# Forgetting attention: the decay as six more contraction rows of the score matmul, in place of scaled values

## The diff under test

G, which is minus F up to the order of sums, is multiplied by 8 (the exp scales the scores by 0.125) and split on GpSimd into three bf16 parts whose sum is G to about 24 bits. A buffer of rows (FOXROWS) holds, per token, for each query head 64 normed channels, the three parts and three ones, and for each key head 64 channels, three times minus one and the three parts. The transposes turn 70 columns of it at a time: each head's queries and keys now lie on partitions 0 to 69 of their own tiles (FOX_Q, FOX_K), where before the two heads lay on partitions 0 to 63 and 64 to 127 of one tile. Transposes of the keys become a job of their own ("L"), one step after the job "K", which keeps the queries. The decay factors, their exp and the scaled copies VP are gone; v is held in bf16 and is read by the value matmuls as it is.

```diff
@@ tiles
-        Vf = [xf(8192 + 4160 * i, 2080)... for i in range(2)]
-        decay = xf(29312, 1024).rearrange("p (w a t c) -> p w t a c", w=4, a=2, t=NT)
+        FOXROWS = [xb(27264 + 1152 * i, 1152).rearrange("p (t n c) -> p t n c", t=4, n=4) for i in range(2)]
+        GPARTS = xb(29568, 384).rearrange("p (t h c) -> p t h c", t=NT, h=8)
+        GREST = xf(29952, 128).rearrange("p (t h) -> p t h", t=NT)
-        VP = [R16[...] ...]
+        FOX_Q = [xb(4096 * i, 4096).rearrange("p (a s) -> p a s", a=2) for i in range(2)]
+        FOX_K = [v.rearrange("p (a s) -> p a s", a=2) for v in (R16[:, 0:4096], xb(8192, 4096))]
+        Vf = [v.rearrange("p (t a c) -> p t a c", t=NT, a=2) for v in (R16[:, 4096:6176], xb(12288, 2080))]
@@ step_jobs
             jobs += [("K", u, g) for u, g in K_AT[kind].get(n, [])]
+            jobs += [("L", u, g) for u, g in K_AT[kind].get(n - 1, []) if u >= 4]
@@ gain_pool, u >= 4
-                e.wait_ge(*k_tp.at(li, pu, pg))
+                e.wait_ge(*(l_tp if pu >= 4 else k_tp).at(li, pu, pg))
+                e.tensor_copy(rows[:, :, 0:2, 64:67], GPARTS[:, 4 * g:4 * g + 4, 2 * (u - 4):2 * (u - 4) + 2, :])
+                e.tensor_copy(rows[:, :, 2:4, 67:70], GPARTS[:, 4 * g:4 * g + 4, 2 * (u - 4):2 * (u - 4) + 2, :])
                 for t in range(0, 4, 2):
-                    ins = e.tensor_tensor(out...[:, t:t + 2], raw...[:, t:t + 2], qkg[1]..., ALU.mult)
+                    ins = e.tensor_tensor(rows[:, t:t + 2, :, 0:64], raw...[:, t:t + 2], qkg[1]..., ALU.mult)
@@ once a layer
-        def decay_of(e, li): ...          # VectorE: 8 subtractions, one min; ScalarE: one exp of 1024
-        def decay_v_pool(e, li, u, q):
-            for T in (2 * q, 2 * q + 1):
-                n = 2 * T + 2
-                for a in range(0, n, 4):
-                    b = min(n, a + 4)
-                    ins = e.tensor_tensor(VP[T % 4][:, a:b], Vf[u % 2][:, a:b], decay[...]..., ALU.mult)
+        def forget_parts_pool(e, li):     # memsets of the ones, then
+            e.tensor_scalar(GREST, Gc[:], 8.0, None, ALU.mult)
+            e.tensor_copy(GPARTS[:, :, :, 0], GREST)
+            e.tensor_tensor(GREST, GREST, GPARTS[:, :, :, 0], ALU.subtract)
+            e.tensor_copy(GPARTS[:, :, :, 1], GREST)
+            e.tensor_tensor(GREST, GREST, GPARTS[:, :, :, 1], ALU.subtract)
+            e.tensor_copy(GPARTS[:, :, :, 2], GREST)
@@ qk_pe, u >= 4, and the new job
-                    ins = e.transpose(bk[:, ...], normed_rows(u, g)[:, ...128 columns...], ident_b[:])
+                    ins = e.transpose(bk[0:70, ...], FOXROWS[g % 2][:, tl, a, 0:70], ident_b[:])
+        def fox_k_pe(e, li, u, g):
+            bk = pbb(job_bank(li, "L", u, g))
+            job_bank_free(e, li, "L", u, g)
+            for tl in range(4):
+                for a in range(2):
+                    ins = e.transpose(bk[0:70, ...], FOXROWS[g % 2][:, tl, 2 + a, 0:70], ident_b[:])
+            ins.then_inc(*l_tp.up(li, u, g))
@@ VectorE
+                e.tensor_copy(FOX_Q[u % 2][0:70, :, g * 512:(g + 1) * 512], bk[0:70])
+        def fox_k_dve(e, li, u, g):
+            e.wait_ge(*l_tp.at(li, u, g))
+            e.tensor_copy(FOX_K[u % 2][0:70, :, g * 512:(g + 1) * 512], bk[0:70]).then_inc(*l_copy.up(li, u, g))
@@ score_pe, u >= 4
-                e.wait_ge(*k_copy.at(li, u, T))
+                e.wait_ge(*l_copy.at(li, u, T))
-                    pa = slice(a * 64, (a + 1) * 64)
-                    ins = e.matmul(pb[b0 + a][:, c0:512], qk[pa, 1, tsl(kb)], qk[pa, 0, q * 512 + c0:(q + 1) * 512], start=True, stop=(jd < 0))
+                    ins = e.matmul(pb[b0 + a][:, c0:512], FOX_K[u % 2][0:70, a, tsl(kb)], FOX_Q[u % 2][0:70, a, q * 512 + c0:(q + 1) * 512], start=True, stop=(jd < 0))
@@ value_pe, u >= 4
-                if m == 0:
-                    e.wait_ge(*vp_pool.at(li, u, T))
+                if u < 6 and i == 0:
+                    e.wait_ge(*ones_pool.at(li, u - 1))
-                        ins = e.matmul(pb[4 + a][:, j * 65:(j + 1) * 65], P[:, at:at + 128], VP[(2 * T + j // 2) % 4][:, m, a, :], ...)
+                        ins = e.matmul(pb[4 + a][:, j * 65:(j + 1) * 65], P[:, at:at + 128], Vf[u % 2][:, m, a, :], ...)
```

More of the change, by code:

```diff
@@ L118, in emit @@
         Vd = [xb(8192 + 4160 * i, 2064).rearrange("p (t c) -> p t c", t=NT) for i in range(2)]
-        Vf = [xf(8192 + 4160 * i, 2080).rearrange("p (t a c) -> p t a c", t=NT, a=2) for i in range(2)]
         PRO = [xb(16512 + 1024 * i, 1024) for i in range(4)]
@@ L127, in emit @@
         MX = [xf(26240 + 512 * i, 256).rearrange("p (h c) -> p h c", h=16) for i in range(2)]
-        decay = xf(29312, 1024).rearrange("p (w a t c) -> p w t a c", w=4, a=2, t=NT)
-        decay_all = xf(29312, 1024)
+        FOXROWS = [xb(27264 + 1152 * i, 1152).rearrange("p (t n c) -> p t n c", t=4, n=4) for i in range(2)]
+        GPARTS = xb(29568, 384).rearrange("p (t h c) -> p t h c", t=NT, h=8)
+        GREST = xf(29952, 128).rearrange("p (t h) -> p t h", t=NT)
         hT = sb("hT", [128, 8, S], BF16)
@@ L152, in emit @@
         Gc = sb("Gc", [128, NT, 8], F32)
-        Gend = sb("Gend", [128, NT, 8], F32)
         subg = sb("subg", [128, 128], F32)
@@ L207, in emit @@
         DB = PRb[:, 3168:3680]
-        VP = [R16[:, 130 * at:130 * (at + n)].rearrange("p (t a c) -> p t a c", t=n, a=2) for at, n in ((0, 10), (10, 12), (22, 14), (36, 16))]
+        FOX_Q = [xb(4096 * i, 4096).rearrange("p (a s) -> p a s", a=2) for i in range(2)]
+        FOX_K = [v.rearrange("p (a s) -> p a s", a=2) for v in (R16[:, 0:4096], xb(8192, 4096))]
+        Vf = [v.rearrange("p (t a c) -> p t a c", t=NT, a=2) for v in (R16[:, 4096:6176], xb(12288, 2080))]
         PWL = [R16[:, 6784:7808].rearrange("p (k c) -> p k c", k=8), TB[0][:].rearrange("p (k c) -> p k c", k=8)]
@@ L279, in emit @@
             sig(n) for n in ("p_mm", "p_raw", "p_sq", "p_sum", "p_rs", "p_qn", "p_rot", "p_qk", "k_tp", "k_copy"))
-        ones_pool, rope_pool, decay_dve, decay_act, vp_pool = (sig(n) for n in ("ones_pool", "rope_pool", "decay_dve", "decay_act", "vp_pool"))
+        ones_pool, rope_pool, parts_pool, fox_const = (sig(n) for n in ("ones_pool", "rope_pool", "parts_pool", "fox_const"))
         pwl_load = [sig("pwl_load%d" % i) for i in range(2)]
         w0_load, p_rs0, p_raw0 = sig("w0_load"), sig("p_rs0"), sig("p_raw0")
+        l_tp, l_copy = sig("l_tp"), sig("l_copy")
         s_mm, e_act, av_mm, o_rl, o_a, o_out, o_free, o_dd, o_ss, o_eps, o_rs, y_dve, y_tp, y_copy = (
@@ L426, in job_bank_free @@
                 else:
-                    e.wait_ge(*{"K": k_copy, "Y": y_copy, "U": pu_copy, "W": pw_act, "F": G_dve}[k].at(li, u, i))
+                    e.wait_ge(*{"K": k_copy, "L": l_copy, "Y": y_copy, "U": pu_copy, "W": pw_act, "F": G_dve}[k].at(li, u, i))
         def br_no(half, dc, n, q):
@@ L679, in forget_sum_dve @@
             e.wait_ge(*G_dve.at(li, "sum", 4))
-            e.tensor_copy(Gend[:], CS[0][:, 8:24, :]).then_inc(*G_dve.up(li, "end"))
             e.wait_ge(*G_dve.at(li, 0, 0))
@@ L880, in gain_pool @@
             if pu >= 0:
-                e.wait_ge(*k_tp.at(li, pu, pg))
+                e.wait_ge(*(l_tp if pu >= 4 else k_tp).at(li, pu, pg))
             e.wait_ge(*p_qn.at(li, u, g))
             if u >= 4:
+                rows = FOXROWS[g % 2]
+                if u == 4 and g == 0:
+                    e.wait_ge(*parts_pool.at(li, 5))
+                e.tensor_copy(rows[:, :, 0:2, 64:67], GPARTS[:, 4 * g:4 * g + 4, 2 * (u - 4):2 * (u - 4) + 2, :])
+                e.tensor_copy(rows[:, :, 2:4, 67:70], GPARTS[:, 4 * g:4 * g + 4, 2 * (u - 4):2 * (u - 4) + 2, :])
                 for t in range(0, 4, 2):
-                    ins = e.tensor_tensor(out.rearrange("p (t c) -> p t c", t=4)[:, t:t + 2], raw.rearrange("p (t c) -> p t c", t=4)[:, t:t + 2], qkg[1][:].unsqueeze(1).to_broadcast([128, 2, 256]), ALU.mult)
+                    ins = e.tensor_tensor(rows[:, t:t + 2, :, 0:64], raw.rearrange("p (t n c) -> p t n c", t=4, n=4)[:, t:t + 2],
+                                          qkg[1][:].rearrange("p (n c) -> p n c", n=4).unsqueeze(1).to_broadcast([128, 2, 4, 64]), ALU.mult)
                 ins.then_inc(*p_qk.up(li, u, g))
@@ L900, in gain_pool @@
             e.tensor_tensor(o16[:, :, 8:16], MC[:, :, 8:16], MS[:, :, 0:8], ALU.add).then_inc(*p_qk.up(li, u, g))
[L903 to L910, removed]
@@ L912, in decay_v_pool @@
-        def decay_v_pool(e, li, u, q):
[L913 to L921, removed]
-            for T in (2 * q, 2 * q + 1):
-                n = 2 * T + 2
-                for a in range(0, n, 4):
-                    b = min(n, a + 4)
-                    ins = e.tensor_tensor(VP[T % 4][:, a:b], Vf[u % 2][:, a:b], decay[:, u - 4, a:b, :, T].unsqueeze(3).to_broadcast([128, b - a, 2, 65]), ALU.mult)
-            ins.then_inc(*vp_pool.up(li, u, q))
+        def forget_parts_pool(e, li):
+            x_region_free(e, li, (3, 4))
```

(57 more changed lines are left out.)

## What the kernel has to compute

```python
logf = transpose(log_sigmoid(fz + fox_forget_b))        # (B, 8, S), one number per head and token
def forgetting_attention(q, k, v, logf):
    scale = dh ** -0.5                                   # dh = 64
    F = jnp.cumsum(logf, axis=-1)
    for q0 in range(0, S, Q_BLOCK):
        ...
        s = einsum('bhqd,bhkd->bhqk', q[q0:kend], k[:kend]) * scale
        s = s + (F[q0:kend, None] - F[None, :kend])
        a = softmax(where(mask, s, -inf))
        out = einsum('bhqk,bhkd->bhqd', a, v[:kend])
```

## The kernel as it stood

| | us |
|---|---|
| kernel before, median of 3 runs | 2773.52 (2769.77 to 3001.16) |
| span of the profiled core (core 2, the slowest) | 2771.6 |
| spans of the 8 cores in that execution | 2746.7 to 2771.6 |
| TensorE busy in that span | 2347.9 (85%) |
| VectorE busy | 1499.2 (54%) |
| ScalarE busy | 1205.4 (43%) |
| GpSimd busy | 845.0 (30%) |
| mean granted clock of TensorE on the two dies | 0.929 and 0.932 |

### One profiled run, no edit

One profiled execution on the slowest core, in us unless ns is written; L12 is line 12 of the kernel. 1 busy time (PEld: TensorE's weight loads), 2 busy tenths in 40 slices (PEclk: granted clock), 3 DMA queues, 4 the chain that ended last, 5 costly groups with the idle time before them and its releaser, 6 DMA issues.

```text
span 2771.6 us, 51742 instructions; the slowest of 8 cores (2746.7 to 2771.6 us)
## 1 busy us (share of the span) xinstructions
PE 2347.9 (85%) x17507; PEld 1276.3 (46%) x17507; DVE 1499.2 (54%) x2870; ACT 1205.4 (43%) x1739; POOL 845.0 (30%) x1095
## 2 busy tenths in 40 slices
PE   3788888878999949996888888888699996799867
PEld 2455555544444424454445555455344443344623
DVE  4577665564454643333875677555644548333356
ACT  4466656655212432222766665666522125222233
POOL 4433344541000122223653344444300001322221
PEclk8799999989999969998999999999899998899989
DMA  5544443332522246686335434343144222668733
GB/s 150 71 65 59 58 59 58 51 50 61 140 39 36 61 126 234 205 256 216 124 96 74 58 59 66 51 69 70 18 104 101 39 35 70 233 199 231 261 129 129
DMA packets 67694, 291.69 MB, mean 105 GB/s; under 512 B 12256, under 2 KB 13552, under 8 KB 57456
## 3 DMA queue, kind: packets, MB, share of 16 engines
q0 software_dynamic: 39104, 211.81, 36.0%
q1 hardware_dynamic: 28336, 76.56, 7.7%
HBM read 336.86 MB, written 97.62 MB: 157 GB/s over the span
## 4 chain that ended last, share of the span: by engine, by line
PE 66%; DVE 15%; issue 9%; ACT 4%; POOL 2%; DMA 2%; another core or an unknown queue 1%; DVEq 1%; SPq 0%; ACTq 0%; POOLq 0%
PE PSa L1342 12%; PE PSa L791 11%; PE PSa L1347 6%; PE PSa L1731 5%; PE PSa L1700 5%; PE PSa L1710 5%; PE PSa L1018 3%; PE PSa L971 3%; PE PSa L960 2%; PE PSa L1025 2%; PE PSa L1358 2%; DVE PR L742 2%; PE PSa L697 1%; DVE TB L518 1%; PE PSa L1804 1%
## 5 line engine op out<-in xcount | busy, mean ns | idle before, releaser
L791 PE MATMUL PSa<-wsl,hT 128*128 128x384 bf16 x1792 | 382.0, 341 | 47.4 <-DVE x_sb L828 18.0
L1342 PE MATMUL PSa<-hT,wsl 128*128 128x512 bf16 x1536 | 365.8, 381 | 1.8 <-DVE yT L1115 1.8
L1374 ACT ACTIVATE TB<-PSa 128x512 bf16<-128x512 f32 x192 | 114.6, 597 | 431.8 <-PE PSa L1342 426.6
L994 ACT ACTIVATE x_sb<-PSa 128x1024 bf16<-128x1024 f32 x224 | 226.8, 1026 | 150.4 <-PE PSa L971 113.3
L987 ACT ACTIVATE x_sb<-PSa 128x1024 bf16<-128x1024 f32 x224 | 226.7, 1024 | 92.8 <-PE PSa L960 91.5
L791 PEld LDWEIGHTS PSa<-wsl,hT 128*128 128x128 bf16 x1792 | 152.7, 100 | 182.2 <-issue 123.3
L1342 PEld LDWEIGHTS PSa<-hT,wsl 128*128 128x128 bf16 x1536 | 150.8, 98 | 184.8 <-issue 5.4
L826 DVE COPY TFa<-PSa 128x256 f32<-128x256 f32 x224 | 94.4, 422 | 228.8 <-PE PSa L791 223.8
L1347 PE MATMUL PSa<-yT,wsl 128*128 128x512 bf16 x768 | 197.1, 379 | 0.0
L926 POOL TENSOR_TENSOR R<-x_sb 128x520 bf16<-128x520 f32 (+1 forms) x160 | 167.6, 1077 | 55.6 <-PE PSa L1025 55.6
L1758 DVE TENSOR_TENSOR TFa<-TFa,PSa 128x512 f32<-128x512 f32 (+2 forms) x112 | 62.1, 554 | 225.8 <-PE PSa L1710 140.1
(11 more groups left out here) (294 smaller groups left out, 4426.8 us busy)
## 6 DMA issues: line engine op xcount, KB each, us to landing
wgu_s<-moe_w_gu POOLq DMA_DIRECT2D x16, 2048.0 KB, 21.1
wsl<-w_mix POOLq DMA_DIRECT2D x48, 384.0 KB
wdn_s<-moe_w_dn POOLq DMA_DIRECT2D x16, 1024.0 KB, 26.6
y_s<-PR SPq DMA_DIRECT2D x28, 512.0 KB
wsl<-w_unit POOLq DMA_DIRECT2D x14, 768.0 KB
x_sb<-x SPq DMA_DIRECT2D x5, 2048.0 KB, 9.1
h_s<-yT SPq DMA_DIRECT2D x32, 256.0 KB, 2.5
x_sb<-x_s SPq DMA_DIRECT2D x4, 2048.0 KB, 10.5
```

Of the source, the lines that this page charges most:

```text
L791: ins = e.matmul(bk[:, 0:384], hT[:, k, tsl(t)], wv[:, k, 0:384], start=(k == 0), stop=(k == 7))
L994: e.activation(P, PSa[:, b0:b0 + 2, :].rearrange("p b c -> p (b c)"), AF.Exp, scale=0.125).then_inc(*e_act.up(li, u, i))
L1342: ins = e.matmul(pb[bg], wv[:, k, :], hT[:, k, qsl(q)], start=(k == 0), stop=(k == 7))
```

## Timing with the edit

Change in run time: -0.32%.

| | before | after |
|---|---|---|
| median of 21 runs | 2773.81 us | 2765.61 us |
| ratio, 95% interval | | 0.9968 (0.9954 to 0.9983) |
| span of the profiled core | 2771.6 us | 2757.9 us |
| TensorE, VectorE, GpSimd busy | 2347.9, 1499.2, 845.0 us | 2351.7, 1465.7, 697.6 us |

The kernel became 0.3% faster; 2.4% slower was forecast. Medians and single runs hold some executions in which one die ran at a lower clock; the ratios leave them out.

A forecast was written before the change was run, and what follows sets the result against it. The prediction took TensorE to set the pace in the forgetting units: 65 + 22 = 87 us added, less some 12 us in the last unit and 7 us in other idle time and removed waits, +68 us: 2841 us, range 2805 to 2875.

The forecast's parts named there:

- the +65 us that the forecast counted for score matmuls one behind the other: Forgetting units' scores: 272 times 512 columns at 0.238 us each, +65 us of TensorE over 8 units in two layers.
- That TensorE sets the pace in the forgetting units: Forgetting units: TensorE busy 71.95 of 80 us in the middle, so work added to it lands mostly on the path.
- with 70 rows the second head's score matmul follows the first: Forgetting units' scores: two 64-row matmuls ran side by side in 0.39 us; 70-row ones no longer fit beside each other.
- The separate turns of queries and keys at +22 us: Forgetting units: 256 more transposes at 0.086 us, +22 us of TensorE; VectorE gets 32 more copies.
- VectorE's gain and its new copies taken as even: VectorE's gain beside a lighter GpSimd was taken to cancel its 32 new copies.
- TensorE's own wait for GpSimd, 2.7 us: Scaling v: 167.6 us of GpSimd work taken away, for which TensorE hardly waited (2.7 us).
- some 12 us of the added work vanish in the last unit, where TensorE has slack,: Last forgetting unit, no projections left, TensorE busy 47.84 of 70 us: some 12 of the added 87 us vanish.
- The way to the other side that the prediction named: Forgetting units: TensorE's idle time absorbs most new work and VectorE shortens tile-end waits (48.7 us), leaving about 2795 us.

## Review

### Why the prediction was wrong

The main cause of the outcome: the +65 us that the forecast counted for score matmuls one behind the other did not exist. Put alone into the old kernel they made it 14 us faster. The rest nearly cancels. With the second turn of queries and keys added to the dense scores in the old kernel, the attention stage took 34.9 us more (1140.9 to 1175.8 us); from there to the new kernel, where GpSimd no longer scales v and the decay factors are no longer made, it took 33.8 us less. Put back alone into the new kernel, as a dummy on scratch data, GpSimd's work cost 48.9 us; the 15 us between the two figures stay open. Together the stage fell by 12.8 us, and the kernel by 0.3%.

- **That TensorE sets the pace in the forgetting units** held only in part. It was busy 72 of 80 us in their middle, but part of its idle time came from VectorE, and that part moved with GpSimd's work (the 33.0 and 51.2 us below).
- **That with 70 rows the second head's score matmul follows the first held, and its price of +65 us is the step that failed.** The prediction saw two 64-row matmuls of 512 columns side by side in 0.39 us and took one matmul's columns as the saving. It did not look at the starts around the pair. TensorE could not load the next weights across the switch between 64-row and 128-row matmuls: 127 ns passed before the pair and 318 ns from the pair to the next job, 448 ns with the 3 ns between the two; with 70 rows the four starts lie 33, 218 and 215 ns apart, 466 ns, and for the narrower diagonal blocks the dense form is 36 to 143 ns shorter. Dense scores alone in the old kernel made it 0.5% faster (ratio 0.9927 to 0.9973). The distances account for some 5 of the 14 us; the granted clock in the forgetting units rose too, from 0.91 and 0.90 to 0.95 and 0.93, and why it did is not shown. The converse run, 64 rows in place of 70 in the new kernel, with both heads in the same half, made it about 40 us slower. The Trainium skill, "TensorEngine Tiling (Array Packing)", section Key Properties, says that changing the tiling mode drains TensorE; by that rule the pair pays at both ends, and these traces agree, with 94 ns more on the way in and 103 ns more on the way out.
- **The separate turns of queries and keys at +22 us** were right on TensorE (20 us more in their groups) and too small in time: a second turn alone in the old kernel made the attention stage 36 us longer. About 12 of these lie ahead of the forgetting units and need GpSimd's scaling beside them: a VectorE instruction of 0.35 us lasts 4.7 us, until GpSimd's burst is over, and the transposes of the second turn wait 3.6 us for the copy behind it. In the new kernel, with the second turn and without the scaling, that part is as long as in the old one (580.7 against 580.0 us). So the 36 us are what the turn costs beside the scaling, and the new kernel does not pay these 12. What brought the rest in the forgetting units, VectorE's copies or their job banks, was not tried apart.
- **VectorE's gain and its new copies taken as even** is the second term that missed. GpSimd's scaling ran in bursts, six instructions in 5.7 us, and a VectorE addition that takes 0.7 us at the median lasted 6.2 us beside one. There was one such stall a layer on each core, and some VectorE instructions stretched less; in the one shown the output tile's release stood behind it. TensorE's wait for this release fell from 48.7 to 33.0 us. With GpSimd's work back as a dummy, it was 51.2 us, VectorE's busy time rose from 152 to 167 us a layer and the kernel took 2807.6 us. So the new copies (16 of 0.68 us a layer) and the lighter GpSimd were not even: VectorE ended 11 us a layer below the old kernel. Readers who look at TensorE's own wait for GpSimd, 2.7 us, as the prediction did, miss this, because the cost goes through a third engine; with that wait nearly taken away and the dummy work kept, the kernel still took 2805.6 us. The Trainium skill, "SBUF — State Buffer", section "SBUF: two separate sides", calls the port pair of VectorE and GpSimd an exclusive lock, which a VectorE instruction with two SBUF inputs also needs. The traces agree in kind: the additions with two SBUF inputs were stretched, while the 224 copies out of PSUM took 422 ns before and after. They differ in extent: the page has the lock held for one instruction, and the 6.2 us addition outlasted six of GpSimd's.
- **That some 12 us of the added work vanish in the last unit, where TensorE has slack,** was in the right direction and is not needed for the result: on core 0, second layer, TensorE was busy 59.1 us there in place of 51.8, and the unit took 80.0 us in place of 77.6. The way to the other side that the prediction named, less GpSimd traffic and shorter waits at tile ends, was real, but it was given only as far as 2795 us, since it kept the scores at 65 us.

### What to carry to other kernels

Before row packing is counted as a saving, look at the starts ahead of and behind the packed group, not at the group alone: a lone pair of 512 columns between dense matmuls gained 18 ns here, and narrower ones lost 36 to 143 ns. When work leaves an engine that nobody seems to wait for, compare the median and the longest duration of its neighbour's instructions; a maximum of nearly nine times the median tells of stalls that a mean hides. And a small sum of large terms, here -14 + 35 - 34 us, has to be forecast with a range as wide as its terms; if two of them meet on a third engine, they cannot be priced one by one.

### What the runs showed of the hardware

- A switch from dense to 64-row matmuls took 94 ns more than a dense successor (127 against 33 ns), and the way back 103 ns more after a side-by-side pair (318 against 215 ns) and 93 ns more after serial 64-row ones (308 against 215 ns). A contraction of 70 rows behaves as the dense form: 33, 218 and 215 ns, against 33, 215 and 215 ns with 128 rows.
- The granted clock is a mean over time spent at 1.2 and at 2.4 GHz. In the forgetting units of core 0 it rose from 0.91 and 0.90 to 0.95 and 0.93 when nothing but the form of the scores was changed to 128 dense rows, and fell from 0.94 to 0.91 in the kernel after when only GpSimd's dummy work was added. That is some 3% of TensorE's time there, which no sum of durations at one clock would hold.
- VectorE and GpSimd: additions of 520 to 527 fp32 values per partition take 0.7 us at the median, and one of 524 took 6.2 us beside a burst of six GpSimd multiplications (5.7 us). An instruction over 128 values with two SBUF inputs, 0.35 us at the median, took 4.7 us: it started 0.9 us before a burst of four (3.7 us) and ended with it. Copies of 256 values out of PSUM keep their 422 ns.
